# A transformer layer on eight cores: another order for the first loads and products, and smaller moves of ones products and last norm steps

**Profile.** How to read it: one execution, slowest core, us unless ns; L and a number is a source line. 1 busy time by engine, 2 the same in 40 slices (tenths; PEclk the granted TensorE clock), 3 DMA queues, 4 the chain that set the end, 5 groups by cost and what they waited for, 6 DMA issues and landing times.

```text
span 3142.9 us, 39412 instructions; the slowest of 8 cores (3112.1 to 3142.9 us)
## 1 busy us (share of the span) xinstructions
PE 3076.5 (98%) x14838; PEld 1434.4 (46%) x14838; DVE 1649.6 (52%) x2148; ACT 642.2 (20%) x1093; POOL 115.3 (4%) x221
## 2 busy tenths in 40 slices
PE   5999999999999999999999999999999999999997
PEld 1444444444444444444444444444444444444476
DVE  6999988365001332123699999855610112221248
ACT  3111122254111111011121113215411110100121
POOL 0000000000000000000000000000000000000000
PEclk8999999999999999999999999999889999999998
DMA  7544436587644754445794444575664444444444
GB/s 171 81 76 73 81 68 124 92 161 176 100 73 78 146 109 81 75 73 102 171 213 81 76 72 71 92 141 95 179 108 80 72 78 80 73 76 81 74 102 148
DMA packets 87402, 322.15 MB, mean 103 GB/s; under 512 B 5936, under 2 KB 22576, under 8 KB 59568
## 3 DMA queue, kind: packets, MB, share of 16 engines
q0 software_dynamic: 31248, 227.03, 43.8%
q1 hardware_dynamic: 55968, 92.59, 10.2%
HBM read 513.06 MB, written 33.55 MB: 174 GB/s over the span
## 4 chain that ended last, share of the span: by engine, by line
PE 97%; DVE 2%; DMA 1%; issue 1%; ACT 0%; DVEq 0%; SPq 0%; ACTq 0%
PE pb L312 92%; PE pb L491 4%; PE pb L326 1%; DMA f<-x 1%; PE pb L337 0%; DVE accH L753 0%; DVE f L1107 0%; PE pb L320 0%; DVE acq L757 0%; DVE ybig L934 0%; DVE u L768 0%; DVE accY L753 0%; ACT hsq L527 0%; DVE cc L970 0%; DVE f L753 0%
## 5 line engine op out<-in xcount | busy, mean ns | idle before, releaser
L312 PE MATMUL pb<-u,slot 128*128 128x512 bf16 x8704 | 1922.4, 383 | 36.6 <-DVE u L768 18.7
L312 PEld LDWEIGHTS pb<-u,slot 128*128 128x128 bf16 x8704 | 856.2, 99 | 1092.5 <-issue 137.1
L312 PE MATMUL pb<-hid,slot 128*128 128x512 bf16 x3584 | 779.9, 381 | 0.0
L1033 DVE SCALAR_TENSOR_TENSOR rs<-pb,rh 128x512 f32<-128x512 f32 x256 | 176.3, 690 | 846.1 <-PE pb L312 844.6
L865 DVE SCALAR_TENSOR_TENSOR cc<-aa,cst,cc 128x1024 f32<-128x1024 bf16 x480 | 575.0, 1278 | 0.0
L312 PEld LDWEIGHTS pb<-hid,slot 128*128 128x128 bf16 x3584 | 351.9, 98 | 427.1 <-issue 17.3
L678 ACT ACTIVATE hid<-rs 128x512 bf16<-128x512 f32 x256 | 161.1, 630 | 1009.9 <-DVE rs L1033 1009.8
L753 DVE TENSOR_TENSOR f<-pb,f 128x512 f32<-128x512 f32 (+1 forms) x224 | 137.5, 614 | 379.5 <-PE pb L312 350.1
L753 DVE TENSOR_TENSOR accY<-pb,accY 128x512 f32<-128x512 f32 (+1 forms) x120 | 74.3, 619 | 111.3 <-ACT pb L663 110.3
L312 PE MATMUL pb<-pA,slot 128*128 128x512 bf16 x512 | 112.4, 379 | 0.6 <-DVE ybig L934 0.6
L491 PE MATMUL pb<-hid,slot 128*128 128x256 bf16 x1024 | 112.4, 273 | 0.0
(11 more groups left out here) (119 smaller groups left out, 1212.7 us busy)
## 6 DMA issues: line engine op xcount, KB each, us to landing
slot<-w_up POOLq DMA_DIRECT2D x64, 1024.0 KB, 10.6
slot<-w_dn POOLq DMA_DIRECT2D x64, 1024.0 KB, 10.6
slot<-w_in POOLq DMA_DIRECT2D x56, 1024.0 KB, 10.8
xres<-x SPq DMA_DIRECT2D x16, 1024.0 KB, 16.0
slot<-w_o POOLq DMA_DIRECT2D x16, 1024.0 KB, 14.8
h_keep<-f SPq DMA_DIRECT2D x4, 4096.0 KB, 20.7
xst<-x SPq DMA_DIRECT2D x64, 256.0 KB, 4.7
f<-x SPq DMA_DIRECT2D x8, 1024.0 KB, 22.2
```

The lines of the kernel that those rows point to most:

```text
L312: inst = e.matmul(bk, lhsT=w[:, k * n + c0:k * n + c0 + 128], rhs=rhs(k), start=(k == 0), stop=(k == nk - 1))
L1033: e.scalar_tensor_tensor(out=rs[n % NRS], in0=bank_of("up", s, q, jj, h), scalar=0.0, in1=r_mlp[h], op0=ALU.max, op1=ALU.mult).then_inc(dv ...
```

**Old kernel.**

| what | value |
|---|---|
| time, median of 3 runs | 3117.16 us (3116.77 to 3117.25) |
| the profiled execution: its own time, its span | 3144.4 us, 3142.9 us |
| TensorE matmul busy | 3076.5 us, 98% |
| VectorE busy | 1649.6 us, 52% |
| ScalarE busy | 642.2 us, 20% |
| TensorE idle before the matmuls with u, all of it in the first 300 us | 36.6 us |
| TensorE busy in 20 to 40, 40 to 60, 60 to 80, 80 to 100 us | 13.73, 12.10, 15.70, 19.05 us |
| granted TensorE clock in the same stretches | 1.00, 0.78, 0.71, 1.00 |
| VectorE busy in 200 to 300 us | 95.24 us |
| TensorE's last matmul of the MLP ends | 3120.1 us |

**Computes.**

```python
u = rms_norm(h, g_pre_mix)                      # h: 16 meta tokens, then x (2048 tokens x 2048)
z, v, g, gate_a, gate_b = split(u @ w_in, [1024, 1024, 1024, 2048, 2048])
y_a = causal_multiscale_pool(z, w_pool_grp, pool_scale) @ w_pool_out
a   = v * sigmoid(g)
y_b = silu(layer_norm(depthwise_conv31(a) + b_dw, ln_g, ln_b)) @ w_conv_out
m   = sigmoid(gate_a) * y_a + sigmoid(gate_b) * y_b
h  += rms_norm(m @ w_o, g_post_mix)
u   = rms_norm(h, g_pre_mlp)
h  += rms_norm(square(relu(u @ w_up)) @ w_down, g_post_mlp)      # hidden width 8192
return h[:, 16:]
```

**Patch.** In pass 0 three tiles instead of two (v 0, g 0, v 1) are multiplied with x times the gain, which goes into two buffers of its own (ux); the two output blocks run side by side, one step of the contraction after the other. ScalarE copies the raw results out of PSUM, and VectorE normalises them later. VectorE makes the inputs ux ahead of the sums of squares. All of half 0 of x is loaded first; half 1 waits for three quarters of the tile g 0, and g 0 and v 1 come in four pieces. ScalarE takes the first tap of six channel blocks, in both passes. The ones products of the layer norm move behind the fourth pair of pool projections in pass 0, and seven evictions move ahead of VectorE's last sums. The ones product of the post-mix norm moves behind the first group of the MLP, one of the next pass's norm goes to another bank, the normalising steps of the last quarter but one are put two at a time at four places, and the order of some row loads between the passes changes.

```diff
+
+    ux = [sb(P0, [128, 16, 512], BF16, "ux"), sb(A0, [128, 16, 512], BF16, "ux")]
+    hsq_u = sb(U0, [128, 8, 4, 256], F32, "hsq")
+    hsq_x = [sb((H0 if i < 4 else S0) + 2048 * i, [128, 2, 256], F32, "hsqx") for i in range(8)]
...
+    def hsq_at(h, k):
+
+        return hsq_x[k] if h == 1 and k < 8 else hsq_u[:, k % 8, 1::2, :]
+
+    def v_at(s, j):
+
+        return vst1[:, j - 2, :] if s == 0 and j in (2, 3) else vst[:, j % 2, :]
...
-    FRONT = [("v", 0), ("g", 0), ("z", 0), ("z", 1), ("v", 1), ("g", 1), ("z", 2), ("z", 3), ("v", 2), ("g", 2),
-             ("gb", 0), ("gb", 1), ("v", 3), ("g", 3)] + [("gb", t) for t in range(2, 8)] + [("ga", t) for t in range(8)]
+    LATER = [("z", 2), ("z", 3), ("v", 2), ("g", 2), ("gb", 0), ("gb", 1), ("v", 3), ("g", 3)] + [
+        ("gb", t) for t in range(2, 8)] + [("ga", t) for t in range(8)]
+    FRONT = [[("v", 0), ("g", 0), ("v", 1), ("z", 0), ("z", 1), ("g", 1)] + LATER,
+             [("v", 0), ("g", 0), ("z", 0), ("z", 1), ("v", 1), ("g", 1)] + LATER]
+    PIECES = {("g", 0, 0): 0, ("v", 0, 1): 1}
...
-        for kind, t in FRONT:
+        for kind, t in FRONT[s]:
...
-    LN_AT = (1, 1)
+    LN_AT = (3, 1)
...
+            def u_pace(s, h):
+
+                return lambda k: e.wait_ge(dve_done, T.at("dve", "u", s, h, k))
+
+            def side_by_side(steps, rhs, pace):
+
+                bks = [next_bank(step, "act") for step, w, c0 in steps]
+                for k in range(16):
+                    pace(k)
+                    for (step, w, c0), bk in zip(steps, bks):
+                        inst = e.matmul(bk, lhsT=w[:, k * 256 + c0:k * 256 + c0 + 128], rhs=rhs(k), start=(k == 0),
+                                        stop=(k == 15))
+                        if k == 15:
+                            inst.then_inc(mm_done, T.up("mm", *step))
+
+            def both(kind, t, h, w):
+                return [((kind, 0, 2 * t + oc, h), w, oc * 128) for oc in range(2)]
+
+            def first_tiles():
+
+                def by_piece(i):
+                    def wait(k):
+                        if k % 4 == 0:
+                            e.wait_ge(piece_in[i][k // 4], 16)
+                    return wait
+
+                def meta_tile(kind, t, w, in_ring=False):
+                    for oc in range(2):
+                        meta_group(kind, 2 * t + oc, w, oc * 128, ring_bank() if in_ring else 6 + oc)
+
+                wv = arrive(("v", 0, 0))
+                wg, wv1 = slots[slot_of[tile_no["g", 0, 0]]], slots[slot_of[tile_no["v", 0, 1]]]
+                side_by_side(both("vr", 0, 0, wv), lambda k: ux[0][:, k, :],
+                             lambda k: e.wait_ge(dve_done, T.at("dve", "ux", 0, 0, k)))
+                side_by_side(both("gr", 0, 0, wg), lambda k: ux[0][:, k, :], by_piece(0))
+                e.wait_ge(dve_done, T.at("dve", "a0", 0, 15))
+                ones_sum(("N1", 0, 0), accY, "act")
+                e.wait_ge(dve_done, T.at("dve", "mss"))
+                ones_sum(("NM",), mss, "act", 7, 16)
+                side_by_side(both("vr", 0, 1, wv) + both("gr", 0, 1, wg), lambda k: ux[1][:, k, :],
+                             lambda k: e.wait_ge(dve_done, T.at("dve", "ux", 0, 1, k)))
+                side_by_side(both("vr", 1, 0, wv1), lambda k: ux[0][:, k, :], by_piece(1))
+                e.wait_ge(dve_done, T.at("dve", "uTm"))
+                meta_tile("v", 0, wv)
+                meta_tile("g", 0, wg)
+                leave(("v", 0, 0))
+                leave(("g", 0, 0))
+                side_by_side(both("vr", 1, 1, wv1), lambda k: ux[1][:, k, :], lambda k: None)
+                meta_tile("v", 1, wv1)
+                leave(("v", 0, 1))
+                w0 = arrive(("z", 0, 0))
+                side_by_side(both("z", 0, 0, w0)[:1], lambda k: u_at(0, k), u_pace(0, 0))
+                e.wait_ge(dve_done, T.at("dve", "a0", 1, 15))
+                ones_sum(("N1", 0, 1), accH, "act")
+                side_by_side(both("z", 0, 0, w0)[1:], lambda k: u_at(0, k), lambda k: None)
+                w1 = arrive(("z", 0, 1))
+                side_by_side(both("z", 1, 0, w1), lambda k: u_at(0, k), lambda k: None)
+                side_by_side(both("z", 0, 1, w0) + both("z", 1, 1, w1), lambda k: u_at(1, k), u_pace(0, 1))
+                meta_tile("z", 0, w0)
+                leave(("z", 0, 0))
+                meta_tile("z", 1, w1, True)
+                leave(("z", 0, 1))
...
                 if s == 0:
-                    for pair in (rest[:2], rest[2:4]):
-                        held = [(kind, t, arrive((kind, 0, t))) if kind != "g" or t > 0 else (kind, t, None)
-                                for kind, t in pair]
-                        for h in range(2):
-                            for i, (kind, t, w) in enumerate(held):
-                                if w is None:
-                                    w = arrive((kind, 0, t))
-                                    held[i] = (kind, t, w)
-                                in_tile(kind, 0, t, (h,), w)
-                        if pair == rest[:2]:
...
-                    rest = rest[4:]
-                for kind, t in rest:
+                    first_tiles()
+                for kind, t in FRONT[s][5 if s == 0 else 0:]:
                     w = arrive((kind, s, t))
-                    in_tile(kind, s, t, (0, 1), w)
+                    in_tile(kind, s, t, w)
                     leave((kind, s, t))
...
-                e.wait_ge(dve_done, T.at("dve", "ay", s, 1, 15))
-                ones_sum(("NO", s, 1), accY, "act")
...
+                            if (q, t, oc, h) == (0, 0, 0, 0):
+                                e.wait_ge(dve_done, T.at("dve", "ay", s, 1, 15))
+                                ones_sum(("NO", s, 1), accY, "act")
...
-                                ones_sum(("N1", s + 1, 1), accH, "act")
+                                ones_sum(("N1", s + 1, 1), accH, "act", 7)
...
 
-            e.wait_ge(dve_done, T.at("dve", "consts"))
-            for h in range(2):
+            def first_squares(h):
                 for k in range(16):
...
+                        e.activation(out=(accY, accH)[h], in_=F[:, h, 0, :], func=AF.Square).then_inc(
+                            act_done, T.up("act", "q0", h, 0))
                     else:
-                        if n >= 8 and (n - 8) % 16:
-                            e.wait_ge(dve_done, T.at("dve", "a0", (n - 8) // 16, (n - 8) % 16))
-                        dst = hsq[:, n % 8, :]
-                    e.activation(out=dst, in_=F[:, h, k, :], func=AF.Square).then_inc(act_done, T.up("act", "q0", h, k))
-                if h == 0:
-                    e.wait_ge(meta_in, 16)
-                    e.activation(out=msq, in_=metaT, func=AF.Square).then_inc(act_done, T.up("act", "msq"))
-                    root(("N1", 0, 0), r_o)
-                    root(("NM",), mrt, 16)
-            root(("N1", 0, 1), r_h)
+                        if k >= 8 and (h, k) != (0, 8):
+                            e.wait_ge(dve_done, T.at("dve", "a0", 0, k if h else k - 8))
+                        e.activation(out=hsq_at(h, k), in_=F[:, h, k, :].rearrange("p (a b) -> p a b", a=2),
+                                     func=AF.Square).then_inc(act_done, T.up("act", "q0", h, k))
+
+            def raw(kind, t, h):
+
+                for j in (2 * t, 2 * t + 1):
+                    half = slice(h * 512, (h + 1) * 512)
+                    e.wait_ge(mm_done, T.at("mm", kind, 0, j, h))
+                    e.activation(out=v_at(0, j)[:, half] if kind == "vr" else sgst[:, j, half],
+                                 in_=bank_of(kind, 0, j, h), func=AF.Copy).then_inc(
...
+            def first_tiles():
+                e.wait_ge(dve_done, T.at("dve", "consts"))
+                first_squares(0)
+                e.wait_ge(meta_in, 16)
+                e.activation(out=msq, in_=metaT, func=AF.Square).then_inc(act_done, T.up("act", "msq"))
+                raw("vr", 0, 0)
+                raw("gr", 0, 0)
+                root(("N1", 0, 0), r_o)
+                root(("NM",), mrt, 16)
+                first_squares(1)
+                raw("vr", 0, 1)
+                raw("gr", 0, 1)
+                raw("vr", 1, 0)
+                for kind in ("v", "g"):
+                    for j in range(2):
+                        meta_evict(kind, j)
+                raw("vr", 1, 1)
+                for j in (2, 3):
+                    meta_evict("v", j)
+                in_evict("z", 0, 0, 0)
+                root(("N1", 0, 1), r_h)
+                in_evict("z", 0, 1, 0)
+                first_gates(0)
+                for j in range(2, 4):
+                    in_evict("z", 0, j, 0)
+                first_gates(1)
+                for j in range(4):
+                    in_evict("z", 0, j, 1)
+                for j in range(4):
...
+            def first_tap(s, j):
+
+                e.wait_ge(dve_done, T.at("dve", "ahalo", s, j if j < 4 else 7))
```

(177 more changed lines are left out.)

5 lines of the change are left out of this document (1 added, 4 removed).

**Effect.** Faster: a run takes 0.54% less time than it did.

The kernel after takes 3100.04 us (median) against 3117.25 us before: 0.9946 of the time, with a 95% interval of 0.9933 to 0.9959, so it is 17.2 us faster.

A forecast was written before the change was run, and what follows sets the result against it. TensorE, busy for 98% of the span, was taken to bound the kernel. Gains of 17.5 us up to the conv projection, 6 from ones products and 2 at the end sum to about 25 us: 3092 us, between 3083 and 3104.

The forecast's parts named there:

- about 29 us ahead: Start of pass 0: five tiles end at 98 us for 77 us of work, putting TensorE about 29 us ahead.
- stays the same in sum: VectorE's work up to the convolution: unchanged in total, with its first product for the convolution again at about 92 us.
- 17 to 18 us earlier: Conv projection behind the layer norm, at 518 us before: starts 17 to 18 us earlier.
- TensorE alone sets the pace after that: From the conv projection on: only TensorE determines the time, so the 17 to 18 us gained there stay.
- 4.6 us and 1.5 us: Moving the ones products: takes away 4.6 us (twice 2.3) and 1.5 us of TensorE's waits.
- The end, 2 us: End of the kernel: without four leftover pairs ahead of it, the last inversion starts about 2 us earlier.
- 17.5 + 6 + 2: Whole kernel: 17.5 us at the conv projection, 6 from the ones products, 2 at the end; about 25 us.

**Why the prediction was right.**

The gain was forecast as 25 us (3092 us) with a range that holds the measured 3100.04 us: the direction and the main mechanism were right, and three sizes were off. The numbers below compare core 4 of both traces; the lead is how much earlier TensorE starts a stage than in the kernel before.

**The main cause.** The new start puts TensorE 21.3 us ahead when it comes to the pool projections of pass 0, because it multiplies three tiles with raw x, makes two or four products from each input instead of one, waits 5.7 us instead of 18.9 us for VectorE's inputs, and runs from 40 to 80 us at a granted clock of 1.00 instead of 0.80 and 0.69. How much each of these parts of the start is worth no run shows. VectorE's chain up to the layer norm ends its taps only 2.7 us earlier, so that this lead is worth little by itself: with the faster start alone the kernel took 3113.8 us, 3.6 us less than before, and TensorE waited 11.1 us for an eviction that VectorE could not start before its last sums. The later place of the norm's products, the early evictions and ScalarE's first taps are what turns the lead into time: with them 15.1 us of it reach the product with W_o. Without a lead no gain shows (3120.0 us with these and the other later moves alone, against 3117.4 us). With the norm's place and the early evictions put back the kernel took 3104.8 and 3106.8 us, with the first taps put back on VectorE 3104.6 to 3107.2 us. The Trainium skill says on its page "TensorE: Matmul & The Clock Gate", in the section "Architectural detail: the array is 16× 32×32, not 1× 128×128", that VectorE and ScalarE take their instructions strictly in order; the trace agrees, with 8.35 us of waiting for an eviction that stands behind VectorE's sums when the norm's place and the early evictions are put back.

**The start, "about 29 us ahead".** Right mechanism, oversized: the lead at the end of five tiles is 24.4 us, since these end at 103.8 us and not at 98 us. The prediction allowed TensorE 21 us without work (98 less 77); it had 25.4 us. The half of x that waits for weights lands late: VectorE idles 3.61 us for it and TensorE 3.24 us; then TensorE waits 1.50 us more, while a reciprocal of 3.35 us stands between VectorE's inputs. Behind the five tiles one wait that the prediction did not have takes 3.0 us more: a meta product waits for a copy by ScalarE, whose queue is held by the pool work on VectorE. 21.3 us are left. That VectorE's work up to the convolution "stays the same in sum" was wrong: it is busy for 70.4 us instead of 65.9 us, with the same idle time, and comes to the convolution at 98.1 us and not at about 92 us.

**The loss at the layer norm, "17 to 18 us earlier" behind it.** Right that part of the lead is lost there, but the place was wrong, and the size came out near partly by luck: the start and the wait in front of the norm were put too high, and the loss behind the norm's products was left out. The projections of pB start 20.1 us earlier, more than forecast, and 15.1 us are left at W_o behind them, less than forecast. TensorE's wait for evictions in front of the norm, which the prediction put at 6 to 7 us, is 1.2 us. The larger loss comes behind the norm's ones products. From the first of these to TensorE's last wait for pB pass 43.4 us, with the change as with the first taps put back on VectorE or with twelve of its taps left out (43.7 us with everything but the start moved). The products stand behind 16 groups now and not 8, so 8 groups (64 products, 13.8 us) that had covered this stretch stand ahead of it, and TensorE runs out of work 2.5 us too early. With these waits, and with a fall of the clock behind them on this core, the projections of pB take 60.24 us instead of 55.25 us. With twelve taps left out the time was 3098.6 us, and the waits for pB did not move by 0.01 us. The step that failed is "TensorE alone sets the pace after that": it waits 2.5 us for pB, and 5.0 us are lost. In the 43.4 us VectorE also makes 16 evictions of the pool projections between the norm's steps, about 0.6 us each; whether pB would come sooner with these placed elsewhere no run shows. The Trainium skill's page "TensorE: Matmul & The Clock Gate", section "Wait — 56ns, not 53.3ns?", gives 215.7 ns from one product of 512 columns to the next at full clock; the trace agrees with 215.8 ns (512 products from 896.54 to 1007.05 us).

**The ones products, "4.6 us and 1.5 us".** The 1.5 us came: the lead grows by 1.7 us when the second norm product has its own bank. The 4.6 us did not. The product was moved behind a group whose last two inputs ScalarE finishes no sooner: TensorE waits 2.08 us for them in each pass where it had waited 2.3 us for the sum. Pass 0 gains 0.05 us, and pass 1 loses 1.6 us on this core, where the clock falls behind the wait (granted 0.81 from 2188 to 2197 us); on a core where it held, the stage is as long as with the product put back (62.91 and 62.97 us). With that product put back the kernel took 3100.1 to 3104.6 us, a ratio of 0.9949 where the whole change has 0.9946. This is the step that failed most clearly: a wait was counted as removed without looking at what the work put in its place needs.

**The end, 2 us.** Right: the span ends 1.9 us nearer to the last product.

In sum: 15.1 + 1.7 + 0.05 - 1.6 + 1.9, about 17.1 us, where 17.5 + 6 + 2 was forecast.

**What to carry to other kernels.**

A lead of one engine is worth what the next engine in the chain lets through: here the faster start needed the moves further on, and those needed the start, so parts tried one at a time would have been priced far too low (3.6 us faster, 2.5 us slower, together 17.2 us faster). Where a sum feeds a long chain on another engine, work put ahead of it fills the wait in front and is missing behind; measure that chain once (43.4 us here, with the evictions that stand in it) and leave that much work behind it. Before a wait is counted as saved, look up what the work that takes its place waits for.

**What had not been expected of the hardware.**

The same short waits end in different clocks on different cores. On cores 4 and 3 of one run of the kernel after, TensorE waited 0.76, 1.43 and 0.33 us within 3 us for pB, the input of the projections behind the layer norm. Stretches there, core 4 and then core 3 (us, busy us and instructions of PE, PEld, DVE, ACT and POOL, granted clock, DMA share, GB/s):

```profile
508.00:512.00 4.00, 2.17 (x6) 0.84 (x7) 3.90 (x8) 1.52 (x2) 0.00 (x0) 0.83 0.02 4
512.00:516.00 4.00, 4.00 (x15) 1.60 (x14) 3.69 (x7) 0.00 (x0) 0.00 (x0) 0.74 0.76 221
```

```profile
508.00:512.00 4.00, 2.25 (x11) 1.03 (x11) 3.90 (x7) 1.52 (x2) 0.00 (x0) 1.00 0.00 0
512.00:516.00 4.00, 4.00 (x20) 1.78 (x19) 3.69 (x7) 0.00 (x0) 0.00 (x0) 1.00 0.86 266
```

Core 4 fell to the lower of the clock's two levels (2.4 and 1.2 GHz) for a part of both stretches, core 3 did not. From the last of these waits to W_o core 4 took 48.52 us and core 3 46.83 us, 1.7 us less. The whole of these projections, 55.25 us without waits (core 4 before), takes 60.24 us on core 4 and 58.46 us on core 3. Five of the eight cores show a mean granted clock of 0.97 from 498 to 560 us, three show 1.00. It is not the waits alone that decide: in the profiled run with twelve taps left out, core 5 had the same three waits, and all eight cores show 1.00. As the slowest core sets the time, a wait of 2.5 us can cost 5 us when eight cores meet it.

The lead at the pool projections also differs from core to core, from 18.8 to 22.3 us with each core set beside itself before, though all run the same program.
